# Two token tiles split by channel halves, value shifts moved from GpSimd to VectorE, and new first and last steps

## The chip, the cores and the metric

One Trainium2 chip, all 8 cores, one program on each with its own data. The cores don't talk to each other. The metric is the time of the slowest core in microseconds. Engines: PE (TensorE), DVE (VectorE), ACT (ScalarE), POOL (GpSimd) and SP, which only issues DMAs.

## What is computed

One hybrid transformer layer for a prompt of 2048 tokens (1024 channels) and for 8 sample tokens with caches. Each core takes 256 prompt tokens as its own (and the others that these look back on) and one sample token.

```
x <- x + gate(c) * W_out( concat_g[ branch_g(h) * silu(gate_path_g) ] ),
h = RMSNorm(x) * (1 + scale(c)) + shift(c),  one combined input projection W_in.
branches: A pooling over windows 2/4/8/16; B dilated attention, 6 heads, 3 dilations, ALiBi;
          C short gated convolution; D window attention, 4 query / 2 key heads, sinks
shift, scale, gate = split(silu(c) @ w_ada + b_ada);   Final RMSNorm, times final_g.
```

Outputs are the normalized rows of prompt and sample and the new cache rows (keys, values, pool and convolution ends).

## The kernel before

Everything is float32, made from three matmuls on the fast format: each operand is split in a high part (ACT, a cast) and a low part (DVE, a subtraction), and `three` adds high x high, high x low and low x high (L708 to L710). A matmul of another kind is a plain float32 one, which the trace shows as two instructions.

**Start.** `strips(j)` (PE, L722) multiplies silu(c) by a 512 column piece of `w_ada`, in two DMA'd halves of 1 MB. `copy_strips` (DVE) moves it out, and `mod_columns(j)` (PE, L731) turns it into columns; j = 0 and 1 are the scale, 2 and 3 the shift, 4 and 5 the gate (`spread`, and `sample_row`, L745, one row of 512 for the sample token). `scale_columns` (DVE) makes `s_col`, the scale times norm_g by channel, out of strips 0 and 1.

**Values.** 11 tiles of tokens go through: `square(i)` (ACT, sum of squares and root), `unit_rows(i)` (DVE, L1321 and L1323), `x_turn(i)` (PE, 8 transposes, L755), `full_part(i)` (DVE, L1332, times `s_col`), `high_part(i)` (ACT, L1067), `low_part(i)` (DVE, L1343), `values(i)` (PE, 24 matmuls against `wv_hi` and `wv_lo`). The weight `w_v` comes in 4 pieces `wv_load(0..3)`; `raw_high` casts each, and the low part of pieces 0 and 1 is made by DVE (`raw_low`, L1365), that of 2 and 3 by POOL (L635). Results go through `v_stage` to `v_dram` in HBM (POOL's queue).

**Projections.** `PROJ` lists 26 tiles of 128 output columns: dk0 dq0 dk1 dq1 dk2 dq2 sk0 sq0 sq1 pu0 pg0 pu1 pg1 and so on. For tile t PE runs one to four groups of 24 matmuls in two PSUM banks in turn, so a group waits until the group two before it has been moved out by ACT or DVE. What moves it out needs `zb`, the shift's column, which DVE takes for each tile first (`shift_column(t)`, L1414 and L1416). DVE's order for tile t is `raw_low(4 + t + 2)` (the low part of the weight two tiles on), `shift_column(t)`, moves, extras. SP loads raw weights into a ring, each load waiting until DVE has split what the buffer held.

After the last dk tile (t = 4) POOL reads the values back from HBM in other orders: 13 DMAs to `v1`, `v4`, `v16`, `svt` and `dec_vn`, all counted on one semaphore, `v_loaded`. Then POOL adds the shift's part `vb` to `svt` (L670 and L672), and, after the dilated attention, to `v1` (`own_values`, L698).

**Attention.** Ten slots: `slot(j)` on each engine, PE with `scores(j)`, `spread_sums` (L882), `turn_probs` (L870), `weigh` (L913), DVE with `weigh_gate` (L1564), `logits` (L1533), `gate_o` (L1575 and L1578). Beside them runs the preparation of `w_out`'s nine pieces k: PE multiplies each by the sample's row (`sample_row_parts`, L926), DVE scales it by the gate (`scale_out`, L1375), ACT and DVE split it one and two slots later. `scale_slot(k)` gives the slot.

**End.** `out_part(b, n, k0, k1)` is the output projection of token block b (128 tokens) and column half n. Between its parts PE runs `sample_out` (L990), which gathers the sample's row from four partition groups into one partition. DVE adds x (`token_half`, L1723; `sample_half` for the sample), ACT squares (L1254), DVE adds the two halves' sums (L1712), ACT takes the root (L1259), DVE inverts it and multiplies by it and by `final_g` (`finish`, L1718), SP stores.

Of the kernel before, what the change touches and what calls it, by code (L numbers as in the profile page):

```python
# [139 lines left out]
def build_program(nc, a):  # L140

    with ExitStack() as ctx:
# [80 lines left out]
        gate_s = lt.put("gate_s", [1, D])  # L223
# [66 lines left out]
        x_s = ep.put("x_s", [1, D])  # L290
        r_s = ep.put("r_s", [1, D])
        junk_o = ep.put("junk_o", [P, D])
        s_part = ep.put("s_part", [P, 256])
# [5 lines left out]
        resid = Plan(svt_at).put("resid", [P, 2, D])  # L299

# [37 lines left out]
        wv_split = sem("wv_split")  # L338
# [30 lines left out]
        row_parts = sem("row_parts")  # L369
        ys_mm = sem("ys_mm")  # L370
# [3 lines left out]
        sq_added = sem("sq_added")  # L374
        fstd_ready = sem("fstd_ready")
# [53 lines left out]
        def split_done(eng, r):  # L429

            if r in (2, 3):
                eng.wait_ge(wv_split, r - 1)
            else:
                eng.wait_ge(raw_split, r + 1 if r < 2 else r - 1)
# [54 lines left out]
        def scale_slot(k):  # L489

            return 1 + k if k < 2 else k
# [39 lines left out]

        V_STORES = {SAMPLE_TILE: 2}
# [6 lines left out]
        def _(sp):  # L539
# [7 lines left out]
            def x_load(i):  # L547
                c0, rows = TILES[TILE_ORDER[i]]
                if i >= 5:
                    sp.wait_ge(h_ready, i - 4)  # L550
                sp.dma_start(x_in[i % 5][0:rows, :], a["x_rows"][c0:c0 + rows, :]).then_inc(x_loaded[i % 5], 16)
# [56 lines left out]
            sp.dma_start(x_s[:], a["x_rows"][SAMPLE0:SAMPLE0 + 1, :]).then_inc(end_loaded, 16)  # L608
            sp.wait_ge(y_ready, 1)
            sp.dma_start(a["y_sample"], r_s[:]).then_inc(out_stored, 16)  # L610
            sp.wait_ge(y_ready, 2)
            sp.dma_start(a["y_prompt"][0:P, :], resid[:, 0, :]).then_inc(out_stored, 16)
            sp.wait_ge(y_ready, 3)
# [6 lines left out]
        def _(pool):  # L620
# [19 lines left out]
            pool.wait_ge(row_done, 2)  # L640
# [15 lines left out]
            for e in range(2):  # L656
# [11 lines left out]
            pool.wait_ge(vb_ready, 1)  # L668
            pool.wait_ge(v_loaded, 16 * 13)
            nc.gpsimd.tensor_tensor(svt[:, 0:5, :], svt[:, 0:5, :], vb[:, 384:512].unsqueeze(1).broadcast_to([P, 5, P]),  # L670
                                    ALU.add).then_inc(v_shifted, 1)
            nc.gpsimd.tensor_tensor(svt[0:64, 5, :], svt[0:64, 5, :], vb[0:64, 384:512], ALU.add).then_inc(v_shifted, 1)  # L672


# [31 lines left out]
        def _(pe):
# [1149 lines left out]
```

## Time and profile before

| | us |
|---|---|
| median of 3 runs | 374.58 (373.61 to 375.04) |
| profiled execution | 373.17, its slowest core's span 371.4 |
| spans of the 8 cores, first to last | 364.2, 370.9, 362.5, 366.4, 371.4, 363.9, 369.3, 367.0 |
| busy in the span of core 4 | PE 333.4, DVE 171.5, ACT 141.2, POOL 32.8 |
| TensorE clock granted, mean by core | 0.970 to 0.980 |

PE is busy for 90% of the span. The time outside the span is 1.8 us. Where no core is named, rows are of core 4, the slowest. The stage of the values runs to about 110 us, the projections to 275, attention to 333, the output to the end.

### The profile page before, as it was taken

How to read it: one execution, taken by the hardware profiler on the slowest of the kernel's cores; microseconds unless marked ns; L12 is line 12 of the kernel's file. 1: busy time of each engine (PE TensorE's matmuls, PEld its weight loads, DVE VectorE, ACT ScalarE, POOL GpSimd, SP SyncE). 2: the span in 40 equal slices, each digit the busy share in tenths (PEclk: the TensorE clock that was granted, in tenths of full speed). 3: DMA queues.
4: the chain of work that ended last, by engine and by line, in shares of the span. 5: the costliest groups of instructions: out<-in, count | busy, mean ns of one | idle time of the engine just before them, and what ended most of it. 6: DMA issues, size and time to landing. Idle time of an engine off the chain costs nothing.

```text
span 371.4 us, 6060 instructions; the slowest of 8 cores (362.5 to 371.4 us)
## 1 busy us (share of the span) xinstructions
PE 333.4 (90%) x2505; PEld 278.7 (75%) x2505; DVE 171.5 (46%) x318; ACT 141.2 (38%) x249; POOL 32.8 (9%) x47
## 2 busy tenths in 40 slices
PE   0576799999999999997999997998999999879992
PEld 0236689777669799997999897967877778657682
DVE  1036737445231131401345744446347788892352
ACT  1217534334131041312334326213436777882231
POOL 0004110010010020008006000010000000200000
PEclk9996899999999999999899998998999999999999
DMA  7999971587731051007995992310301323520002
GB/s 163 287 324 354 307 275 46 165 296 252 277 101 57 2 205 58 0 2 230 302 345 178 67 227 96 115 59 2 112 3 58 116 63 111 178 94 2 2 0 113
DMA packets 18276, 52.40 MB, mean 141 GB/s; under 512 B 2719, under 2 KB 3032, under 8 KB 18120
## 3 DMA queue, kind: packets, MB, share of 16 engines
q1 hardware_dynamic: 15448, 43.35, 36.4%
q0 software_dynamic: 2800, 8.65, 9.0%
q8 instruction: 20, 0.33, 0.4%
q14 instruction: 8, 0.07, 0.1%
HBM read 47.45 MB, written 4.57 MB: 140 GB/s over the span
## 4 chain that ended last, share of the span: by engine, by line
PE 80%; DVE 5%; ACT 5%; DMA 5%; issue 3%; SPq 1%; ACTq 0%; DVEq 0%
PE psum L708 19%; PE psum L709 18%; PE psum L710 18%; PE psum L856 5%; PE psum L913 5%; PE psum L870 4%; DMA x_in<-x_rows 3%; PE psum L722 3%; PE psum L755 2%; DMA w_raw<-w_tiles 1%; PE psum L926 1%; DVE w_lo L1365 1%; DVE x_in L1323 1%; PE psum L882 1%; ACT gate_bc L1056 1%
## 5 line engine op out<-in xcount | busy, mean ns | idle before, releaser
L708 PE MATMUL psum<-h_hi_b,w_hi 128*128 128x260 f32 (+3 forms) x288 | 87.3, 303 | 4.2 <-ACT q L1137 2.3
L709 PE MATMUL psum<-h_lo_b,w_hi 128*128 128x260 f32 (+3 forms) x288 | 86.3, 300 | 0.0
L710 PE MATMUL psum<-h_hi_b,w_lo 128*128 128x260 f32 (+3 forms) x288 | 86.0, 299 | 0.0
L708 PEld LDWEIGHTS psum<-h_hi_b,w_hi 128*128 128x128 f32 x288 | 56.1, 195 | 6.3 <-ACT q L1137 2.5
L709 PEld LDWEIGHTS psum<-h_lo_b,w_hi 128*128 128x128 f32 x288 | 56.2, 195 | 0.0
L710 PEld LDWEIGHTS psum<-h_hi_b,w_lo 128*128 128x128 f32 x288 | 56.2, 195 | 0.0
L1365 DVE TENSOR_TENSOR w_lo<-w_raw,w_hi 128x1024 fp32r<-128x1024 f32 x26 | 32.2, 1242 | 42.1 <-ACT w_hi L1096 32.3
L1096 ACT CAST w_hi<-w_raw 128x1024 fp32r<-128x1024 f32 x26 | 27.1, 1047 | 28.3 <-PE psum L710 16.8
L722 PE MATMUL psum<-ada,c_silu 128*32 128x512 f32 x96 | 15.2, 752 | 10.4 <-DMA ada<-w_ada 10.4
L708 PE MATMUL psum<-wv_hi,h_hi_a 128*128 128x384 f32 x40 | 15.6, 389 | 6.5 <-DVE h_lo_a L1343 5.9
L1183 ACT ACTIVATE lg<-lg,stats 128x1024 f32<-128x1024 f32 (+1 forms) x20 | 19.1, 954 | 4.6 <-DVE stats L1533 4.6
L708 PE MATMUL psum<-wv_hi,h_hi_b 128*128 128x512 f32 (+1 forms) x48 | 20.1, 419 | 0.0
L709 PE MATMUL psum<-wv_lo,h_hi_b 128*128 128x512 f32 (+1 forms) x48 | 18.9, 395 | 0.0
L710 PE MATMUL psum<-wv_hi,h_lo_b 128*128 128x512 f32 (+1 forms) x48 | 18.9, 393 | 0.0
L870 PE MATMUL psum<-consts,lg 128*128 128x128 f32 (+1 forms) x128 | 18.3, 281 | 0.4 <-ACT p_t L1196 0.4
L1198 ACT COPY p_t<-psum 128x1024 f32<-128x1024 f32 x12 | 12.1, 1010 | 13.7 <-PE psum L870 13.7
L1533 DVE CUSTOM_DVE_ANT_0 lg<-psum,consts 128x1024 f32<-128x1024 f32 x12 | 14.2, 1223 | 5.0 <-PE psum L856 5.0
L1056 ACT ACTIVATE gate_bc<-x_in 128x1024 f32<-128x1024 f32 (+1 forms) x11 | 11.6, 1056 | 12.6 <-DMA x_in<-x_rows 12.6
L856 PE MATMUL psum<-kd,q 64*32 64x128 f32 (+4 forms) x216 | 15.2, 364 | 1.0 <-DVE stats L1533 1.0
L870 PEld LDWEIGHTS psum<-consts,lg 128*128 128x128 f32 (+1 forms) x128 | 13.4, 139 | 3.2 <-issue 2.8
L1139 ACT ACTIVATE kd<-psum,zb 128x320 f32<-128x320 f32 (+2 forms) x7 | 3.5, 503 | 31.3 <-PE psum L710 29.9
L722 PEld LDWEIGHTS psum<-ada,c_silu 128*32 128x32 f32 x96 | 2.7, 122 | 16.8 <-issue 12.6
(242 smaller groups left out, 591.3 us busy)
## 6 DMA issues: line engine op xcount, KB each, us to landing
w_raw<-w_tiles SPq DMA_DIRECT2D x26, 512.0 KB, 7.0
ada<-w_ada SPq DMA_DIRECT2D x12, 1024.0 KB, 10.2
x_in<-x_rows SPq DMA_DIRECT2D x10, 512.0 KB, 11.8
w_raw<-w_out SPq DMA_DIRECT2D x9, 512.0 KB, 3.4
consts<-const SPq DMA_DIRECT2D x1, 1947.0 KB, 12.4
v<-v_dram POOLq DMA_DIRECT2D x4, 384.0 KB, 11.3
v<-v_dram POOLq DMA_DIRECT2D x1, 1536.0 KB, 21.7
v_dram<-v_stage POOLq DMA_DIRECT2D x5, 256.0 KB, 3.5
```

The costliest lines, as they stand in the source:

```text
L708: pe.matmul(out, hi, mhi, start=start, stop=False)
L709: pe.matmul(out, hi, mlo, start=False, stop=False)
L710: return pe.matmul(out, lo, mhi, start=False, stop=stop)
L722: m = pe.matmul(psum[32 * c:32 * c + 32, 7 if j < 4 else 6, :], c_silu[:, 4 * r + c, :], ada[ADA_BUF[n]][:, c, :], start=(r == 0), stop=(r ...
L856: m = pe.matmul(psum[r0:r1, b, at:at + k_.shape[-1]], q_, k_, start=True, stop=True)
L870: m = pe.transpose(psum[0:w, 4 + x // 512, x % 512:x % 512 + P], lg[s % 3][:, x:x + w], ident)
L913: m = pe.matmul(o, v, pt, start=(x == 0), stop=(x == last))
L1056: nc.scalar.activation(junk_x[0:rows, :], x_in[i % 5][0:rows, :], ACT.Square, accum_out=small[0:rows, i:i + 1]).then_inc(sumsq, 1)
L1096: nc.scalar.copy(dst, raw).then_inc(raw_hi, 1)
L1183: nc.scalar.activation(lg[s % 3][:, 0:u.width], lg[s % 3][:, 0:u.width], ACT.Exp, scale=-1.0, bias=stats[:, c:c + 1], accum_out=stats[:, c ...
L1365: dve.tensor_tensor(dst, raw, hi.bitcast(F32), ALU.subtract).then_inc(raw_split, 1)
L1533: dve.tensor_tensor_reduce(out=lg[s % 3][:, 0:u.width], in0=src, in1=u.off, scale=u.slope, scalar=neg_sink[:, u.head:u.head + 1] if u.swa ...
```

## The change

It has five parts.

1. **Start in halves.** Tiles 0 and 1 are scaled, cast, subtracted in two halves of 4 channel blocks (`full_half`, `high_half`, `low_half`). `scale_columns(x)` makes half of `s_col` from one strip. PE starts `values(0)` with channel blocks 0 to 3 when the first half is there, does `mod_columns(1)` after block 1, and waits for the second half at block 4; `x_turn(2)` moves into `values(1)`. SP loads pieces 0 and 1 of `w_v` ahead of strip 1's two megabytes. The low parts of pieces 2 and 3 go from POOL to DVE.
2. **Sample rows on four groups of partitions.** The gate row is made by four narrow matmuls (`sample_gate`) in place of two, and everything of the sample's row stays on 4 x 32 partitions to its end: `sample_out` is gone, `sample_squares` (one matmul of one column) sums the squares across.
3. **Value shifts on DVE.** `window_values` (`svt`) comes behind tile sq1, `own_values` (`v1`) in slot 8.
4. **`scale_slot`** is 1, 1, 2, 2, 3, 4, 5, 5, 6 for k = 0 to 8; it was 1 to 8 with 2 twice.
5. **Last half in two quarters.** The last 512 columns of block 1 are projected 256 at a time; `final_g` is multiplied in beforehand into `y_g`, the last sum of squares joins through the root's bias, and ACT and DVE each scale one half at the end.

```diff
 def scale_slot(k):
-    return 1 + k if k < 2 else k
+    return (1, 1, 2, 2, 3, 4, 5, 5, 6)[k]
...
             x_load(0)
+            wv_load(0)
+            wv_load(1)
             ada_load(2)
             ada_load(3)
-            wv_load(0)
-            wv_load(1)
+            wv_load(2)
             x_load(1)
-            wv_load(2)
             wv_load(3)
...
-            for r in range(2, 4):
-                pool.wait_ge(raw_hi, r + 1)
-                k = slice(2 * r, 2 * r + 2)
-                nc.gpsimd.tensor_tensor(wv_lo[:, k, :], wv_far[r - 2][:].rearrange("p (k c) -> p k c", k=2),
-                                        wv_hi[:, k, :].bitcast(F32), ALU.subtract).then_inc(wv_split, 1)
...
+            def sample_gate():
+                for c in range(4):
+                    m = pe.matmul(psum[32 * c:32 * c + 32, 6, 0:256], consts[:, C_SELS:C_SELS + 1].broadcast_to([P, 32]),
+                                  mod[:, 256 * c:256 * c + 256], start=True, stop=True)
+                m.then_inc(row_done, 1)
...
+            def sample_squares():
+                pe.wait_ge(sq_done, 1)
+                pe.matmul(psum[:, 7, 256:257], consts[:, C_ONE:C_ONE + 1].broadcast_to([P, P]), small[:, 40:41],
+                          start=True, stop=True).then_inc(sample_sum, 1)
...
                 out_part(0, 1, 0, 7)
                 spread_sums(NPAIR - 1)
-                sample_out()
                 weigh(NPAIR - 1)
                 out_part(1, 0, 0, 7)
+                sample_squares()
...
-                out_part(1, 1, 0, Y)
+                out_part(1, 1, 0, Y, 0, 256)
+                pe.wait_ge(res_ready, 2)
+                out_part(1, 1, 0, Y, 256, 512)
...
+            def window_values():
+                dve.wait_ge(v_loaded, 16 * 13)
+                dve.tensor_tensor(svt[:, 0:5, :], svt[:, 0:5, :], vb[:, 384:512].unsqueeze(1).broadcast_to([P, 5, P]),
+                                  ALU.add).then_inc(v_shifted, 1)
+                dve.tensor_tensor(svt[0:64, 5, :], svt[0:64, 5, :], vb[0:64, 384:512], ALU.add).then_inc(v_shifted, 1)
...
                 if t == 0:
                     raw_low(4 + 2)
+                if t == last_tile("sq"):
+                    window_values()
```

VectorE's list in the projections, tiles sq1 (its `zb` is the last row with `consts`), pu0 and pg0. Before:

```order
L1414 TENSOR_TENSOR zb_52<-psum,consts_49 128x1 [waits group_done]
L1365 TENSOR_TENSOR w_lo2_108<-w_raw2_125,w_hi2_107 128x1024 [waits group_done,raw_hi]
L1416 COPY zb_52<-psum 128x1 [waits group_done]
L1452 TENSOR_SCALAR z_u_101<-psum,zb_52 128x264 [waits zb_ready,group_done]
L1365 TENSOR_TENSOR w_lo0_68<-w_raw3_126,w_hi0_66 128x1024 [waits group_done,raw_hi]
```

And of the changed kernel:

```order
L1460 TENSOR_TENSOR zb_52<-psum,consts_49 128x1 [waits group_done]
L1586 TENSOR_TENSOR svt_122<-svt_122,vb_118 128x640 [waits v_loaded]
L1588 TENSOR_TENSOR svt_122<-svt_122,vb_118 64x128
L1400 TENSOR_TENSOR w_lo2_108<-w_raw2_125,w_hi2_107 128x1024 [waits group_done,raw_hi]
L1462 COPY zb_52<-psum 128x1 [waits group_done]
L1498 TENSOR_SCALAR z_u_101<-psum,zb_52 128x264 [waits zb_ready,group_done]
```

Two additions, the first with a wait on `v_loaded`, now stand ahead of the weight's low part and of pu0's `zb`.

VectorE's list at the start, from the first strip's columns on (`wv_far0` is piece 2 of `w_v`, `h_lo_a` the low part of a token tile). Before:

```order
L1321 RECIPROCAL small_51<-small_51 128x1 [waits std_ready,strip_copied]
L1323 TENSOR_SCALAR x_in0_78<-x_in0_78,small_51 128x1024 [waits dve_link]
L1295 COPY strip_rows0_88<-psum 128x512 [waits mod_mm,strip_half]
L1365 TENSOR_TENSOR wv_lo_75<-w_raw0_64,wv_hi_74 128x1024 [waits raw_hi]
L1308 TENSOR_TENSOR s_col_91<-psum,mod_cols_90 128x16 [waits mod_mm]
L1309 SCALAR_TENSOR_TENSOR s_col_91<-s_col_91,mod_cols_90 128x16 [waits dve_link]
L1332 TENSOR_TENSOR x_in0_78<-psum,s_col_91 128x1024 [waits xt_done,dve_link]
L1343 TENSOR_TENSOR h_lo_a_61<-x_in0_78,h_hi_a_60 128x8x128 [waits hi_ready]
```

And of the changed kernel:

```order
L1358 TENSOR_SCALAR x_in0_78<-x_in0_78,small_51 128x1024 [waits dve_link]
L1400 TENSOR_TENSOR wv_lo_75<-w_raw0_64,wv_hi_74 128x1024 [waits raw_hi]
L1335 TENSOR_TENSOR x_in0_78<-psum,s_col_91 128x512 [waits xt_done]
L1343 TENSOR_TENSOR h_lo_a_61<-x_in0_78,h_hi_a_60 128x4x128 [waits hi_ready]
L1400 TENSOR_TENSOR wv_lo_75<-w_raw1_65,wv_hi_74 128x1024 [waits raw_hi]
L1313 COPY strip_rows0_88<-psum 128x512 [waits mod_mm,strip_half]
L1400 TENSOR_TENSOR wv_lo_75<-wv_far0_72,wv_hi_74 128x1024 [waits raw_hi]
L1327 TENSOR_TENSOR s_col_91<-psum,mod_cols_90 128x8 [waits mod_mm]
L1328 SCALAR_TENSOR_TENSOR s_col_91<-s_col_91,mod_cols_90 128x8 [waits dve_link]
L1335 TENSOR_TENSOR x_in0_78<-psum,s_col_91 128x512 [waits xt_done,dve_link]
L1343 TENSOR_TENSOR h_lo_a_61<-x_in0_78,h_hi_a_60 128x4x128 [waits hi_ready]
```

The first half of the token tile now comes ahead of the second strip's copy, and three pieces of `w_v` are split before the second half.

## Rows read from the trace of the kernel before

**Rows 1.** The page's head.

```profile
span 371.4 us, 6060 instructions; the slowest of 8 cores (362.5 to 371.4 us)
```

**Rows 2.** Windows: us, then busy by engine (instructions), PEclk, DMA share, GB/s.

```profile
50.00:110.00 60.00, 60.00 (x341) 45.22 (x340) 27.98 (x38) 23.27 (x38) 4.85 (x9) 1.00 0.55 193
```

**Rows 3.** PE's timeline: start, length, line, operation, [idle before <- releaser].

```profile
21.58 3.63 PE L722 MATMUL psum<-ada,c_silu 128*32 128x512 f32 x16
26.03 1.05 PE L731 MATMUL psum<-consts,strip_rows 128*128 128x2 f32 x8 [0.82 <-DVE strip_rows L1295]
...
41.99 0.58 PE L708 MATMUL psum<-wv_hi,h_hi_a 128*128 128x384 f32 x1 [1.83 <-DVE h_lo_a L1343]
...
48.64 0.42 PE L708 MATMUL psum<-wv_hi,h_hi_a 128*128 128x384 f32 x1
```

**Rows 4.** The tile w_raw, DMAs of w_v pieces 0 and 1: issue and landing.

```profile
L556 SPq DMA_DIRECT2D w_raw<-w_v x2: 765/2424/4082, 6.3 to 10.4; - x2
...
DMA to landing us min/median/max: 15.6/17.1/18.5
```

**Rows 5.** DVE's timeline at the start, unit_rows of tiles 2 and 3.

```profile
35.66 2.80 DVE L1323 TENSOR_SCALAR x_in<-x_in,small 128x1024 f32<-128x1024 f32 x1
...
42.28 0.75 DVE L1323 TENSOR_SCALAR x_in<-x_in,small 128x1024 f32<-128x1024 f32 x1
```

**Rows 6.** DVE's timeline in the projections, while PE works on pu0.

```profile
189.02 1.23 DVE L1365 TENSOR_TENSOR w_lo<-w_raw,w_hi 128x1024 fp32r<-128x1024 f32 x1 [1.81 <-ACT w_hi L1096]
190.16 0.15 DVE L1416 COPY zb<-psum 128x1 f32<-128x1 f32 x1
```

**Rows 7.** POOL's timeline, the read back of the values and the first addition.

```profile
167.03 4.79 POOL L649 DMA_DIRECT2D v<-v_dram  x7 [34.16 <-PE psum L710]
...
197.71 1.57 POOL L670 TENSOR_TENSOR svt<-svt,vb 128x640 f32<-128x640 f32 x1 [22.45 <-DMA dec_vn<-v_dram]
```

**Rows 8.** Timelines of ACT (moving out pu0) and PE (first matmul of pg0).

```profile
190.41 0.48 ACT L1139 ACTIVATE z_u<-psum,zb 128x264 f32<-128x264 f32 x1 [1.42 <-DVE zb L1416]
...
192.56 0.28 PE L708 MATMUL psum<-h_hi_b,w_hi 128*128 128x260 f32 x1
```

**Rows 9.** Windows, as rows 2, while the values are read back.

```profile
190.00:195.00 5.00, 5.00 (x44) 5.00 (x43) 1.91 (x4) 1.58 (x3) 0.00 (x0) 1.00 1.01 365
```

**Rows 10.** Chain of waits, PE after an idle of 2.25 us.

```profile
175.47 0.66 PE psum L708
...
178.79 0.16 PE psum L709
```

**Rows 11.** Core 6: span and clock, POOL's addition, DVE's zb of pg0.

```profile
core 6: 369.3 us, clock 0.978
...
200.92 1.57 POOL L670 TENSOR_TENSOR svt<-svt,vb 128x640 f32<-128x640 f32 x1 [24.70 <-DMA dec_vn<-v_dram]
...
194.99 0.16 DVE L1416 COPY zb<-psum 128x1 f32<-128x1 f32 x1 [0.51 <-PE psum L710]
```

**Rows 12.** Chain of waits (sample_row), PE's timeline (sample_row_parts, same shape as sample_gate).

```profile
128.62 1.82 PE psum L745 x4
...
301.79 0.64 PE L926 MATMUL psum<-w_raw,y_t 128*32 128x256 f32 x8
```

**Rows 13.** PE's timeline at the end of attention and in the output.

```profile
325.13 1.24 PE L913 MATMUL psum<-p_t,svt 128*64 128x128 f32 x16 [1.40 <-ACT p_t L1196]
...
330.47 1.24 PE L913 MATMUL psum<-p_t,svt 128*64 128x128 f32 x16 [0.96 <-DVE gate_r L1564]
...
346.26 1.89 PE L990 MATMUL psum<-s_part,consts 128*1 128x256 f32 x8
```

**Rows 14.** DVE's timeline, the contended gate_o and the last block.

```profile
320.87 1.69 DVE L1578 SCALAR_TENSOR_TENSOR y_t<-gates,vb_small,y_t 128x128 f32<-128x128 f32 x1
...
364.86 0.69 DVE L1723 TENSOR_TENSOR resid<-psum,x_own 128x512 f32<-128x512 f32 x1 [3.33 <-PE psum L710]
...
367.05 1.28 DVE L1718 SCALAR_TENSOR_TENSOR resid<-resid,small,final_g 128x1024 f32<-128x1024 f32 x1
```

More of the change, by code:

```diff
@@ L530, in half, with halves @@
             return slice(512 * (j % 2), 512 * (j % 2) + 512)
+        HALVED = 2
+        def halves(i, x=1):
+            return i + min(i, HALVED) + x + (i < HALVED)
         V_STORES = {SAMPLE_TILE: 2}
@@ L761, in values @@
                 w = groups[i][3]
-                pe.wait_ge(h_ready, i + 1)
+                pe.wait_ge(h_ready, halves(i, 0 if i < HALVED else 1))
                 if i >= 2:
@@ L766, in values @@
                 for k in range(KD):
-                    if i == 0 and k == 4:
+                    if i == 0 and k == 2:
+                        mod_columns(1)
+                    if i == 0 and k == 6:
                         x_turn(1)
+                    if i == 1 and k == 4:
+                        x_turn(2)
+                    if i < HALVED and k == 4:
+                        pe.wait_ge(h_ready, halves(i))
                     if i == 0 and k % 2 == 0:
@@ L1036, in _ @@
                     spread_shift()
-                    for j in range(4, 6):
-                        sample_row(j)
+                    sample_gate()
                 if t == POOL_AT:
@@ L1067, in high_part, with high_half @@
                 nc.scalar.copy(h_cols(1, c0, c0 + rows), hf(i)).then_inc(hi_ready, 1)
+            def high_half(i, x):
+                c0, rows = TILES[TILE_ORDER[i]]
+                act.wait_ge(hf_ready, halves(i, x))
+                k = slice(4 * x, 4 * x + 4)
+                nc.scalar.copy(h_cols(1, c0, c0 + rows)[:, k, :], hf(i)[:, k, :]).then_inc(hi_ready, 1)
             def raw_high(r):
@@ L1253, in square_half, with quarter, square_quarter @@
                 act.wait_ge(res_ready, n + 1)
-                nc.scalar.activation(junk_o[0:rows, half(n)], src, ACT.Square,
+                nc.scalar.activation(junk_o[0:rows, half(n + 1)], src, ACT.Square,
                                      accum_out=small[0:rows, at:at + 1]).then_inc(sq_done, 1)
+            def quarter(x):
+                return slice(512 + 256 * x, 768 + 256 * x)
+            def square_quarter(n, x, at):
+                act.wait_ge(res_ready, n + 1)
+                nc.scalar.activation(junk_o[:, quarter(x)], resid[:, 1, quarter(x)], ACT.Square,
+                                     accum_out=small[:, at:at + 1]).then_inc(sq_done, 1)
@@ L1268, in _ @@
-            root(1, P, 36)
-            for n in range(2):
-                square_half(4 + n, P, resid[:, 1, half(n)], 34 + n)
-            root(2, P, 37)
+            act.wait_ge(res_ready, 1)
+            nc.scalar.activation(junk_o[:, 0:256], r_s[:], ACT.Square, accum_out=small[:, 40:41]).then_inc(sq_done, 1)
+            split_high(3)
+            act.wait_ge(sample_sum, 1)
+            nc.scalar.activation(small[:, 44:45], psum[:, 7, 256:257], ACT.Sqrt, scale=1.0 / (32 * D),
+                                 bias=eps).then_inc(fstd_ready, 1)
@@ new lines, in _ @@
+            for n in range(2):
+                square_half(1 + n, P, resid[:, 0, half(n)], 32 + n)
+            root(1, P, 36)
+            square_half(3, P, resid[:, 1, half(0)], 34)
+            square_quarter(4, 0, 35)
+            square_quarter(5, 1, 37)
+            act.wait_ge(sq_done, 6)
+            act.wait_ge(root_bias, 1)
+            nc.scalar.activation(small[:, 39:40], small[:, 37:38], ACT.Sqrt, scale=1.0 / D, bias=small[:, 38:39]).then_inc(
+                fstd_ready, 1)
+            act.wait_ge(y_scaled, 1)
@@ L1273, in _ @@
+            nc.scalar.activation(resid[:, 1, 512:1024], y_g[:, 512:1024], ACT.Identity, scale=small[:, 39:40]).then_inc(
+                y_ready, 1)
         @block.vector
@@ L1652, in slot @@
                     split_low(0)
+                    own_values()
                 if j == PDIL + 3:
```

219 lines of the change are left out of this document (118 added, 101 removed).

## The prediction

> **What bounds the kernel now.** I read the page's head first [rows 1], then windows of each stage, then the timelines around each edit, and the DVE list of both kernels, since it is DVE that gets most of the moved work. PE is the bound: in the values' stage it is busy for all of 60 us [rows 2], and so it goes on, but for about 20 us of start, few idles of 1 to 2 us in the projections, four at the end of attention, and a tail of some 6 us behind the last matmul. So an edit pays only if it removes work of PE or an idle of PE, and costs only if it makes PE idle. I make the sum on core 4, whose span of 371.4 is the whole's, and then look at which core ends last after the change.
>
> **Start, in halves.** The last thing needed before PE runs without a break is the start of values(2), at 48.64 on core 4 [rows 3]. After the change `w_v` pieces 0 and 1 pass strip 1's two megabytes, so strip 1's second half lands when piece 1 landed before: 10.4 + 15.6 = 26.0 [rows 4]. From there the chain is: 8 strip matmuls, half of 3.63, to 27.9 [rows 3]; six slow matmuls of values(0) at 0.32, to 29.9; mod_columns(1) at 1.05, to 30.9 [rows 3]; on DVE and ACT the scale's second half (0.4), full half (0.65), high half (0.6), low half (0.7), all half of whole rows, to 33.3; square(1), 1.5, and unit_rows(1), 0.9, to 35.1, raw_low(3) 1.2, x_turn(1) beside it; the two halves of tile 1 to 38.4, where values(1) starts, against 41.99 before. Then unit_rows(2) and (3), x_turn(2), full, high and low part of tile 2, to 45.7. That is 2.9 us ahead of 48.64. Part of it is that POOL no longer works at the same time as DVE: unit_rows(2) took 2.80 before, where the same instruction takes 0.75 [rows 5]. But on core 4 values(1) also ran its first ten matmuls at the 1.2 GHz level after an idle of 1.83 (0.58 at 41.99) [rows 3], worth some 1.6, and after the change PE idles 1.5, 0.6, 1.0 and 1.3 us in pieces on the way, so it may be slow again. Bounds 1.3 and 2.9; I take 2.4, nearer the upper since no single idle is longer than 1.8. From there on PE has no gaps to 173 us, and the gain is carried along.
>
> **Sample's gate.** sample_row took 1.82 on PE. The four narrow matmuls have the shape of sample_row_parts, 0.64 for four [rows 12]. Gain 1.2, on PE's path. Nothing hides it.
>
> **Value shifts on DVE, the part that costs.** `window_values` waits on DVE for the count of all 13 read backs. The lists show what is queued behind it: the weight's low part and pu0's `zb`. ACT moves pu0's first group out only when `zb` is there [rows 8], and PE's pg0 needs that bank. Before, POOL took this wait: issued from 167.03, the last read back landed at 197.7, after POOL had waited 22.45 [rows 7], while DVE's `zb` for pu0 was done at 190.3 [rows 6] and pg0 started at 192.56 [rows 8]. After: landing 197.7, two additions about 1.0 (an estimate between 0.69 for 512 and 1.23 for 1024 columns), low part 1.15 and `zb` 0.15 [rows 6], ACT 0.5 [rows 8], hand-overs 0.2, so pg0 starts at 200.7. PE idles 8.1 us on core 4. Two corrections. The DMA engines are full there, 365 GB/s at a share of 1.01 [rows 9], and one weight load of 0.52 MB, released by DVE at 190.2 before, can't start while DVE waits: 0.52 / 365 gives 1.4 us that the read backs win. Bounds 0 and 1.4; I take 1.4. And PE comes back at the 1.2 GHz level: after an idle of 2.25 us ten matmuls took from 175.47 to 178.79 where the next takes 0.16 [rows 10], so 3.3 in place of 1.6, a cost of 1.7. Net loss on core 4: 8.4.
>
> The Trainium skill, "DMA: Bandwidth & Descriptors", section "Queues, rings and completion order", says that each DMA engine takes the queues that have work in turn. By that rule POOL's queue has the engines to itself once SP's is empty, and the credit would be the whole 1.4; without it the sum below would end 1.4 higher, at 378.0. Nothing else in the sum hangs on it.
>
> On other cores it is worse. Core 6 ends at 369.3, its read back is complete at 200.9, and its `zb` for pg0, which comes with the end of that tile's 24 matmuls, 3.0 after their start, stands at 194.99 [rows 11]. So pg0 started at 192.0 and would start at 200.9 + 3.0 = 203.9: 11.9, or 12.2 with both corrections. Core 6 becomes the last: 369.3 + 12.2 = 381.5, core 4 379.8.
>
> `own_values` on DVE in slot 8 costs about 0.95 there, beside `raw_low` and `scale_out` that have left the slot (2.3 together), so nothing on the path.
>
> **Attention's end.** The w_out pieces move up by up to two slots. DVE then does three of them (3.6) in slots 3, 4 and 5. Slot 4 does so before without PE waiting. From slot 7 PE idled 1.40 and 0.96 [rows 13], and then twice a little under 0.5, each behind DVE or ACT. The first comes behind a `gate_o` of 1.69 (its others take 0.45) that ran while POOL added `own_values` [rows 14]; the others stand behind DVE's list in the last slots, which gets 1.2 to 2.4 shorter per slot. What remains of the first is ACT's copy, about 0.7. Gain 3.3 - 1.0 = 2.3; bounds 1.0 and 3.3.
>
> **Output.** `sample_out` takes PE 1.89 [rows 13] and goes. It covered DVE's weigh_gate (0.3 and a hand-over), so 0.4 comes back as an idle, and `sample_squares` adds about 0.2. Gain 1.2.
>
> **Last quarter.** Before, from the last matmul on: residual 0.69 from 364.86, square, sum, root, inverse, product 1.28 to 368.33 [rows 14], so 3.5. After, on 256 columns: residual 0.4, square 0.55, no sum, root 0.3, inverse 0.2, then ACT and DVE side by side on 512 columns each, 0.65: 2.25 with hand-overs. Gain 1.25, less 0.25, an estimate, for 54 short matmuls in place of 27 long ones. Net 1.0. The Identity on ACT needs no new table load as far as the trace goes: after the roots of the values the first Identity runs without one.
>
> **Sum.** Gains on any core: 2.4 + 1.2 + 2.3 + 1.2 + 1.0 = 8.1. Core 6: 381.5 - 8.1 = 373.4; core 4: 379.8 - 8.1 = 371.7. The slowest is at 373.4, 2.0 above 371.4. The profiled execution took 373.17, 1.4 under the median of the runs, 374.58; I put the 2.0 on the median: **376.6 us**. A measurement of this kernel can tell about 0.5%, 1.9 us, from no change, so this lies on that bound, slightly slower.
>
> **Rivals.**
>
> *A. The landing on core 6 is an accident of this execution.* Core 4 landed its read backs 30.7 us after the first issue [rows 7]; core 6 came 3.2 later than core 4, though it is the faster core by its span. If all are like core 4, the net loss of 8.4 and the gains of 8.1 cancel: 374.9, no change. For it: core 4, and its landing is 3.2 us ahead of core 6's. Against: the slowest of eight is always an extreme one.
>
> *B. The start gains little and nothing comes back to the read backs.* 376.6 + 1.4 + 1.1 (start 1.3) + 1.3 (attention's end 1.0) = 380.4. For it: four idles on the way of tile 1.
>
> *C. Faster.* The price of the wait is the landing's time, one to one. It decides at a landing 2.0 us earlier than taken on the slowest core: below that the change gains. Should the read backs win all the DMA time that SP leaves while DVE waits, and land 4 us earlier, it gives 372.6; with the full start and end gains, 371.
>
> *D. PE doesn't wait for it.* If the DMAs were in before DVE comes to the wait, all the gains would stand: 374.58 - 8.1 = 366.5. Against: on core 4 DVE is through even with pu0's `zb`, which stands behind the wait after the change, 7.4 us before the landing [rows 6, 7], and on core 6 the gap is wider [rows 11].
>
> **How the numbers follow.** Forecast 0.42, A 0.30, B 0.14, C 0.10, D 0.04. Two in ten outside: C's far end and D below, B's far end above, so 372.5 to 380.3. Within 0.5% (372.7 to 376.45) lie A and a part of the forecast: 0.38. Faster: C and D, 0.13. Slower: the rest, 0.49.
>
> **What would show it.** In the profile after: DVE idle some 10 us behind sq1, released by a DMA from v_dram; PE idle 7 to 11 us before pg0, slow for 3 us after; values(2) near 46 us; no POOL work but DMAs; the four idles before the output down to one; under 2.5 us from the last matmul to the last store's issue. The forecast is wrong if PE's idle before pg0 is under 5 us, or if values(2) starts after 48.

## The result

| | before | changed |
|---|---|---|
| median, us | 374.1 (371.86 to 375.04, 4 runs) | 377.05 (375.74 to 378.86, 4 runs) |
| profiled execution, us | 373.17 | 375.74 |
| span of the slowest core | 371.4 (core 4) | 373.7 (core 2) |
| spans of the 8 cores | 362.5 to 371.4 | 368.3 to 373.7 |
| ratio, 95% interval | 1 | 1.010 (1.006 to 1.014) |

The change makes the kernel 1% slower. The forecast was 376.6. A second comparison (e5 below) gave 1.011 (1.003 to 1.019). A program on eight cores has a second, slower state in some executions, with a lower clock on part of the cores; the ratios leave those out, and the table below leaves out e3, two of whose profiled cores were in it.

The page's head of the changed kernel, as [rows 1]:

```profile
span 373.7 us, 6120 instructions; the slowest of 8 cores (368.3 to 373.7 us)
PE 332.6 (89%) x2530; PEld 281.5 (75%) x2530; DVE 169.9 (45%) x329; ACT 141.1 (38%) x252; POOL 23.3 (6%) x42
```

PE is as busy as before (333.4), though the change removed some 3 us of its work: time at the slow clock took their place. PE's timeline, core 2, as [rows 3] and [rows 13]:

```profile
38.41 0.44 PE L694 MATMUL psum<-wv_hi,h_hi_a 128*128 128x384 f32 x1 [1.11 <-DVE h_lo_a L1343]
...
45.50 0.45 PE L694 MATMUL psum<-wv_hi,h_hi_a 128*128 128x384 f32 x1 [0.89 <-DVE h_lo_a L1378]
...
196.13 0.56 PE L694 MATMUL psum<-h_hi_b,w_hi 128*128 128x260 f32 x1 [7.28 <-ACT z_u L1132]
...
327.60 0.63 PE L863 MATMUL psum<-consts,lg 128*128 128x128 f32 x4 [0.61 <-ACT p_t L1197]
...
335.56 1.24 PE L906 MATMUL psum<-p_t,svt 128*64 128x128 f32 x16 [1.25 <-DVE gate_r L1624]
...
338.20 0.63 PE L863 MATMUL psum<-consts,lg 128*128 128x128 f32 x4 [0.45 <-ACT p_t L1197]
...
351.19 1.24 PE L906 MATMUL psum<-p_t,svt 128*64 128x128 f32 x16 [0.49 <-DVE gate_r L1624]
```

And core 0, whose PE has the longest idle:

```profile
195.30 0.56 PE L694 MATMUL psum<-h_hi_b,w_hi 128*128 128x260 f32 x1 [10.67 <-ACT z_u L1132]
```

The row names ACT's moving out of `z_u`, but that waits in turn for `zb`, and `zb` stands behind VectorE's wait. VectorE's timeline, core 2, as [rows 6]:

```profile
193.14 0.82 DVE L1586 TENSOR_TENSOR svt<-svt,vb 128x640 f32<-128x640 f32 x1 [9.80 <-DMA dec_vn<-v_dram]
193.88 0.28 DVE L1588 TENSOR_TENSOR svt<-svt,vb 64x128 f32<-64x128 f32 x1
194.09 1.21 DVE L1400 TENSOR_TENSOR w_lo<-w_raw,w_hi 128x1024 fp32r<-128x1024 f32 x1
195.22 0.14 DVE L1462 COPY zb<-psum 128x1 f32<-128x1 f32 x1
```

and POOL's, whose first read back is issued 4 us earlier than in [rows 7]:

```profile
163.41 4.81 POOL L650 DMA_DIRECT2D v<-v_dram  x7 [34.84 <-PE psum L696]
```

From the addition's start (193.14) to pg0's first matmul (196.13) it is 2.99 us; the sum had 3.0. All eight cores have this 2.99. So pg0 starts at the landing plus 3.0, and what PE could have done earlier is waited away. Before pg0, PE idles 7.1 to 10.7 us (mean of the eight cores 8.75); in the kernel before no core idles there.

The output, engine by engine (PE's last matmul, then DVE, SP), as [rows 14]:

```profile
367.98 0.28 PE L696 MATMUL psum<-wo_hi,y_lo 128*128 128x256 f32 x1
```
```profile
368.30 0.42 DVE L1787 TENSOR_TENSOR resid<-psum,x_own 128x256 f32<-128x256 f32 x1 [1.56 <-PE psum L696]
...
370.01 0.49 DVE L1822 TENSOR_SCALAR resid<-y_g,small 128x512 f32<-128x512 f32 x1
```
```profile
370.70 0.33 SPq L620 DMA_DIRECT2D y_prompt<-resid  x1
```

From the last matmul's start to the last store it is 2.72 us, on every core. Before it was 3.95, here on core 4:

```profile
364.42 0.40 PE L710 MATMUL psum<-wo_hi,y_lo 128*128 128x512 f32 x1
```
```profile
368.37 0.35 SPq L614 DMA_DIRECT2D y_prompt<-resid  x1
```

**Where the time went.** One core tells too little, since the cores differ by up to 9 us. The table has means over the eight cores of each profiled execution, in us, worked out from the timelines: the start of values(2); the first read back's issue; from there to the first scores that wait for `stats` (near 280); from there to PE's last matmul; the mean span; the slowest core's span. Kernels e1 to e12 are those of the next section.

| | values(2) | read backs | to scores | to last matmul | mean span | slowest |
|---|---|---|---|---|---|---|
| before | 46.9 | 165.4 | 109.3 | 85.2 | 366.9 | 371.4 |
| changed | 45.0 | 162.7 | 120.2 | 82.9 | 371.6 | 373.7 |
| changed again (e5) | 45.5 | 163.6 | 118.6 | 82.9 | 370.9 | 372.7 |
| e1 additions late | 44.4 | 162.0 | 106.9 | 83.2 | 357.8 | 359.8 |
| e10 the same again | 46.0 | 163.3 | 108.4 | 83.1 | 360.6 | 366.3 |
| e2 before, additions on VectorE | 46.7 | 165.3 | 119.2 | 85.2 | 376.7 | 381.3 |
| e4 additions on POOL | 45.2 | 162.9 | 108.4 | 82.9 | 360.0 | 365.8 |
| e9 one tile later | 45.5 | 163.3 | 117.0 | 83.4 | 369.5 | 373.0 |
| e6 no start | 47.6 | 165.7 | 108.4 | 83.4 | 363.6 | 367.3 |
| e7 no ends | 45.6 | 164.6 | 107.2 | 83.9 | 362.8 | 365.6 |
| e8 old slots | 46.0 | 163.9 | 107.3 | 84.7 | 361.6 | 368.2 |
| e11 own_values late | 45.3 | 163.5 | 108.4 | 82.4 | 360.1 | 363.2 |
| e12 and sums earlier | 45.7 | 163.6 | 108.9 | 81.9 | 360.2 | 364.8 |

The loss stands in one column. From the read backs to the scores the changed kernel needs 9 to 11 us more than before; every other stage is shorter. The mean span grows by 4.0 to 4.7, the slowest core's by only 1.3 to 2.3.

### The profile page after: what moved, and what is told of

It is laid out like the page before. It is cut to its first block, busy times and chain, and to the rows that moved or that the text cites. A ratio compares the mean times of both kernels' runs of the same rounds, so it can differ in the third digit from the quotient of the medians.

```text
span 373.7 us, 6120 instructions; the slowest of 8 cores (368.3 to 373.7 us)
## 1 busy us (share of the span) xinstructions
PE 332.6 (89%) x2530; PEld 281.5 (75%) x2530; DVE 169.9 (45%) x329; ACT 141.1 (38%) x252; POOL 23.3 (6%) x42
## 4 chain that ended last, share of the span: by engine, by line
PE 69%; DMA 12%; DVE 5%; ACT 5%; issue 4%; POOL 2%; SPq 1%; ACTq 0%; POOLq 0%; DVEq 0%
PE psum L694 17%; PE psum L695 16%; PE psum L696 16%; DMA dec_vn<-v_dram 6%; DMA ada<-w_ada 5%; PE psum L849 4%; PE psum L906 4%; PE psum L863 3%; PE psum L708 3%; PE psum L743 2%; DMA w_raw<-w_tiles 2%; DVE w_lo L1400 1%; POOL v L650 1%; ACT w_hi L1093 1%; PE psum L717 1%
## 5 line engine op out<-in xcount | busy, mean ns | idle before, releaser
L694 PE MATMUL psum<-h_hi_b,w_hi 128*128 128x260 f32 (+3 forms) x288 | 88.6, 308 | 10.7 <-ACT z_u L1132 7.3
L695 PE MATMUL psum<-h_lo_b,w_hi 128*128 128x260 f32 (+3 forms) x288 | 87.5, 304 | 0.0
L696 PE MATMUL psum<-h_hi_b,w_lo 128*128 128x260 f32 (+3 forms) x288 | 87.4, 303 | 0.0
L694 PEld LDWEIGHTS psum<-h_hi_b,w_hi 128*128 128x128 f32 x288 | 57.6, 200 | 12.6 <-DVE w_lo L1400 7.5
L695 PEld LDWEIGHTS psum<-h_lo_b,w_hi 128*128 128x128 f32 x288 | 57.6, 200 | 0.0
L696 PEld LDWEIGHTS psum<-h_hi_b,w_lo 128*128 128x128 f32 x288 | 57.6, 200 | 0.0
L708 PEld LDWEIGHTS psum<-ada,c_silu 128*32 128x32 f32 x96 | 2.5, 119 | 18.8 <-issue 12.2
L694 PE MATMUL psum<-wo_hi,y_hi 128*128 128x512 f32 (+1 forms) x45 | 16.0, 356 | 0.0
L696 PE MATMUL psum<-wo_hi,y_lo 128*128 128x512 f32 (+1 forms) x45 | 15.7, 349 | 0.0
## 6 DMA issues: line engine op xcount, KB each, us to landing
consts<-const SPq DMA_DIRECT2D x1, 1947.0 KB, 12.2
```

The lines of the kernel that those rows point to most:

```text
L694: pe.matmul(out, hi, mhi, start=start, stop=False)
L695: pe.matmul(out, hi, mlo, start=False, stop=False)
L696: return pe.matmul(out, lo, mhi, start=False, stop=stop)
L708: m = pe.matmul(psum[32 * c:32 * c + 32, 7 if j < 4 else 6, :], c_silu[:, 4 * r + c, :], ada[ADA_BUF[n]][:, c, :], start=(r == 0), stop=(r ...
```

## Experiments

**Theory:** the whole loss is VectorE's in-order wait behind sq1, and the other four parts are worth what the sum said. **Rivals:** the wait only hides another that is due at the same point; the other parts gain little; the price is the return at the slow clock and not the idle's length.

**e1, the additions later.** All else as in the changed kernel.

```diff
-                if t == last_tile("sq"):
+                if t == last_tile("pg"):
                     window_values()
```

> The changed kernel with one line moved: window_values stands behind pg1 on VectorE instead of behind sq1, three tiles of about 5 us later. My theory, that the wait for the read backs is the whole loss: in the changed kernel's trace core 2, the slowest, idled 7.28 us on PE before pg0 and came back at the slow clock for another 1.7 (19 instructions in the 5 us from 195, where 34 would fit into the 3.87 us that PE was busy; 15 x 0.114). Both go: 9.0 off the median of 377.05, so 368.0, range 366.5 to 369.0, with no PE idle over 1 us between 176 and 230. Rival, the wait only shows up elsewhere: the weights of the tiles behind (split by VectorE, DMA'd beside the read backs) are late as well, PE idles again before pu1 or pg1, and less than 5 us are gained: 372 or more.

Measured: 0.977 of before (0.968 to 0.986). No idle above 0.4 us is left between 176 and 216 on any core. VectorE, core 7, in the changed order:

```profile
199.57 0.16 DVE L1462 COPY zb<-psum 128x1 f32<-128x1 f32 x1
199.65 0.81 DVE L1586 TENSOR_TENSOR svt<-svt,vb 128x640 f32<-128x640 f32 x1
200.38 0.28 DVE L1588 TENSOR_TENSOR svt<-svt,vb 64x128 f32<-64x128 f32 x1
```

The addition has no wait before it. Nothing else was late behind sq1, so the first rival falls. The stage from read backs to scores is 10 to 13 us shorter than in the changed kernel (108.4 and 106.9 against 120.2 and 118.6). The place is four tiles behind sq1, though the expectation says three.

**e2, the move alone.** The kernel of before, with this and nothing else:

```diff
-            pool.wait_ge(v_loaded, 16 * 13)
-            nc.gpsimd.tensor_tensor(svt[:, 0:5, :], ...
...
+                if t == last_tile("sq"):
+                    window_values()
```

> The kernel of before with one part of the change alone: window_values on VectorE behind sq1, nothing else. Theory, the wait's price stands apart from the gains: the read backs are issued about 4 us later than in the changed kernel, as is everything on PE, so the wait costs the same as there, an idle of 7 to 12 us before pg0 and 1.7 of slow clock: 374.1 + 9.0 to 12.2 = 383 to 386. The difference to the changed kernel (377.05) is then the worth of the other four parts, 6 to 9 us. Rival, the other parts gained little (under 3 us): this kernel ends within 3 us of the changed one, 377 to 380.

Measured: the one execution that counts took 383.11, where five of before on that chip have a median of 372.5 (370.9 to 374.4): 10.6 more. One execution gives no interval. PE's timeline, core 0 and then core 2:

```profile
199.09 0.56 PE L703 MATMUL psum<-h_hi_b,w_hi 128*128 128x260 f32 x1 [10.23 <-ACT z_u L1130]
```
```profile
198.55 0.56 PE L703 MATMUL psum<-h_hi_b,w_hi 128*128 128x260 f32 x1 [6.63 <-ACT z_u L1130]
```

The mean idle is 8.0, and the stage is 9.9 longer than before (119.2 against 109.3), which leaves 1.9 for the slow clock. The move alone costs 10, the changed kernel loses 1% or some 4: the other parts gain about 6. e10 gives the same from the other side, below.

**e3, the five that are needed come first.** The wait stays behind sq1, but covers `svt` alone, whose read backs are issued ahead of the others (PE's own wait is then for the other eight).

```diff
+            sv_load(svt[:, 0:3, :], win[HA:SAME].rearrange("(b q) c -> q b c", q=P))
...
             dil = v_dram[:, 0:384]
...
-                dve.wait_ge(v_loaded, 16 * 13)
+                dve.wait_ge(sv_loaded, 16 * 5)
```

> The changed kernel with window_values kept behind sq1, but its five read backs (svt, 0.39 MB of 3.7 MB) issued first and counted on a semaphore of their own, on which alone VectorE waits. Theory, the price is the landing of the last of 13: the five land within 10 us of their issue, about 172, before VectorE comes to them at 182, and PE doesn't wait before pg0; 368.0 as with the additions moved late. Rival, the DMA engines work on all read backs side by side, so the five land only a few us ahead of the last (issue + 20 to 28): PE still waits 2 us or more, 371 to 376.

Measured: 0.979 (0.971 to 0.987). The tile `svt` and VectorE's timeline, core 4:

```profile
DMA to landing us min/median/max: 7.3/7.6/13.7
```
```profile
181.07 0.15 DVE L1464 TENSOR_TENSOR zb<-psum,consts 128x1 f32<-128x1 f32 x1
181.14 0.82 DVE L1590 TENSOR_TENSOR svt<-svt,vb 128x640 f32<-128x640 f32 x1
```

In the changed kernel, where the five were issued behind seven larger ones, the same tile has, on core 0:

```profile
DMA to landing us min/median/max: 3.1/21.2/21.8
```

The line also counts a later store out of `svt`, which took 13.7 in the first and 3.1 in the second; the five read backs alone took 7.3 to 8.3 and 21.1 to 21.8. Same engine, same place in the list, no wait. So the place behind sq1 isn't wrong in itself: the wait covered eight read backs that the additions don't use, and the five that they do use were issued behind seven of them. The order is what counts here. On core 0 of the changed kernel the five had landed by 190.7, and the last of all 13, `dec_vn`, landed at 192.3, so a wait for the five alone, in the old order, would have ended only 1.6 earlier.

**e4, the additions back on POOL,** all else changed.

> The changed kernel with window_values alone taken back to POOL, behind the 13 read backs, as before; all else changed. Theory, the place of the wait matters and the engine of the additions doesn't: POOL waits there, and its two additions (1.57 and 1.44 beside VectorE) only stretch one or two VectorE instructions by half a us, which PE doesn't notice: within 0.7 us of the kernel with the additions late on VectorE, so about 368. Rival, POOL's additions hold up VectorE at a point where PE needs it: 1 us or more slower than that kernel.

Measured: 0.981 (0.968 to 0.993); stage by stage the table can't tell it from e10. POOL and VectorE, core 4:

```profile
195.97 1.56 POOL L670 TENSOR_TENSOR svt<-svt,vb 128x640 f32<-128x640 f32 x1 [22.42 <-DMA dec_vn<-v_dram]
```
```profile
196.69 1.92 DVE L1406 TENSOR_TENSOR w_lo<-w_raw,w_hi 128x1024 fp32r<-128x1024 f32 x1 [2.88 <-ACT w_hi L1099]
```

The `w_lo` beside POOL's addition takes 1.92 instead of 1.23, and has slack for it; only core 1 shows an idle, of 0.48. POOL waited 22 us without cost, since only DMA issues stand behind it. VectorE waited 10.5 in e2 (mean of its cores) at a price of 10.

**e5, the changed kernel again.**

> The changed kernel as it is, once more, beside the kernels that leave one part out. What it settles: between 205 and 225 us its trace shows a granted clock of 0.81 on all eight cores, some 3.5 us of PE time, where the kernel with the additions late (e1_shift_late) shows 1.00. Theory, the 0.81 belongs to that one execution: here it is gone or elsewhere, and the loss behind sq1 is the idle (7 to 11) and 1.5 to 2.5 of half clock. Rival, it follows from PE's stop and start on all cores together: it is there again, 10 to 20 us behind pg0, and is part of the price of the wait. The time against before: 1.005 to 1.014 again.

Measured: 1.011 (1.003 to 1.019), PE idles 7.0 to 10.2 before pg0 (mean 9.5). Windows of core 2 in the first execution (columns as in [rows 2]), and of core 7 in this one:

```profile
195.00:200.00 5.00, 3.87 (x19) 3.90 (x20) 2.08 (x4) 1.48 (x3) 3.12 (x5) 0.54 0.62 79
205.00:210.00 5.00, 5.00 (x41) 5.00 (x41) 3.16 (x11) 1.42 (x2) 0.00 (x0) 0.90 1.14 71
210.00:215.00 5.00, 5.00 (x39) 5.00 (x38) 3.46 (x11) 2.01 (x5) 0.00 (x0) 0.81 0.86 221
```
```profile
195.00:200.00 5.00, 2.49 (x11) 2.52 (x12) 3.46 (x6) 1.48 (x3) 3.33 (x5) 0.50 0.44 130
205.00:210.00 5.00, 5.00 (x43) 5.00 (x43) 3.09 (x9) 1.62 (x3) 0.00 (x0) 1.00 0.91 120
210.00:215.00 5.00, 5.00 (x43) 5.00 (x42) 4.58 (x13) 1.66 (x4) 0.00 (x0) 1.00 0.75 202
```

The half clock behind pg0 is in both, the 0.81 only in the first; e2 and e9, which stop in the same way, don't have it either. So I don't count it to the price. From pg0 to the tile near 235 the first execution takes 40.1 and this one 39.0 (means), which makes up 1.2 of the 1.6 by which the two differ in that stage (120.2 and 118.6).

What the return at the slow clock costs can be read between pg0 and that tile, where nothing else makes PE wait in this execution. PE, core 7 of this execution:

```profile
197.51 0.56 PE L694 MATMUL psum<-h_hi_b,w_hi 128*128 128x260 f32 x1 [7.02 <-ACT z_u L1132]
```
```profile
235.86 0.39 PE L694 MATMUL psum<-h_hi_b,w_hi 128*128 128x264 f32 x1 [1.62 <-ACT gates L1134]
```

It is 38.35 here, and 38.95 in the mean of the eight cores. e1 has 36.74 on every core, so the return costs 2.2 (1.6 to 2.8 by core). In e2 it is 38.98, against 37.02 on every core of before: 2.0.

**e9, one tile later,** behind pu0 instead of sq1.

> The changed kernel with window_values one tile later, behind pu0 instead of behind sq1. Theory, the wait is priced one to one from the moment at which its tile's work would have been due: with the additions out of the way (e1_shift_late, core 7) the zb of pu0 comes at 185.3 and that of pg0 at 190.8, so the point of arrival moves 5.5 later and the idle on PE shrinks by up to 5.5, from 7 to 10.7 to 1.5 to 5.2, and stands before pu1 instead of pg0: 5 to 5.5 off the changed kernel's 377, 371.5 to 373, 0.995 of before. Rival, most of the loss is the return at the slow clock and not the idle's length: any stop costs nearly the same, under 3 us gained, 1.003 or more.

Measured: 1.005 (1.002 to 1.008). VectorE and PE, core 2:

```profile
196.85 0.82 DVE L1586 TENSOR_TENSOR svt<-svt,vb 128x640 f32<-128x640 f32 x1 [7.68 <-DMA dec_vn<-v_dram]
```
```profile
201.04 0.59 PE L694 MATMUL psum<-h_hi_b,w_hi 128*128 128x264 f32 x1 [6.57 <-ACT gates L1134]
```

The idle is 4.2 to 7.3 (mean 6.6), 2.9 less than in e5, not 5.5 less. VectorE's own wait shrank by 4.3 (12.0 to 7.7, means of eight). Two things took back the rest. The last landing came 1.8 later: from the first issue to the addition 31.3, against 29.4 (again means). And behind sq1 PE still had work in hand for 2.5 us when VectorE stopped (a wait of 12.0, an idle of 9.5), behind pu0 only for 1.1 (7.7 and 6.6).

By its numbers this is what the rival had said: under 3 us gained, 1.003 or more. Its mechanism is still not the right one. From where pg0 stands in the list to the tile near 235 e9 takes 45.5, 8.8 more than e1, and 6.6 of that is the idle: the return costs 2.1. So at mean idles of 6.6, 8.0 and 9.5 us (e9, e2, e5) the return costs 2.1, 2.0 and 2.2, and the rest of the price in this stretch is the idle itself. Of the 2.9 less of idle the stage shows only 1.6 (117.0 and 118.6), since e9's cores lost 1.5 more at the slow clock near 250, which varies from one execution to the next, as the last section shows.

**e6, e7, e8: one part undone each,** from e1. e6 has the start of before, e7 the sample's rows, `sample_out` and the last half of before, e8 this:

```diff
-            return (1, 1, 2, 2, 3, 4, 5, 5, 6)[k]
+            return 1 + k if k < 2 else k
```

> e1_shift_late with the start undone: whole tiles 0 and 1, w_v behind strip 1, low parts of pieces 2 and 3 on POOL; the other parts of the change stand. My prediction's term for the start is 2.4 (bounds 1.3 to 2.9): 2.4 slower than e1_shift_late, whose fast runs stood at 0.977 of before, so 0.984, and values(2) starts near 48 instead of 45.5. Rival, the start is worth more than its idle because PE also leaves the slow clock earlier: before lost 8 to 12 us to clocks below full in all its cores' spans, e1_shift_late 2 to 8: then 4 us or more, 0.988.

> e1_shift_late with the sample's rows, sample_out and the last half as in before. My prediction's terms are 1.2 for the sample's gate, 1.2 for the output, 1.0 for the last quarter: 3.4 slower than e1_shift_late, 0.986 of before. The traces so far make it 1.2, 1.2 (1.89 less an idle of 0.49 and 0.2) and 1.23. Rival, a part of it lies beside other work: under 2 us.

> e1_shift_late with scale_slot as in before (1 to 8), nothing else. My prediction's term was 2.3 for this and the quiet POOL, four idles in the last slots down to one. In the changed kernel's trace they are 0.61, 1.25 and 0.45 against 1.40, 0.96, 0.45 and 0.46. Theory now: the new slots take away what they were to, but own_values (0.95 on VectorE ahead of weigh_gate) puts 1.25 back; with the old slots VectorE has a whole-piece scale and a low part more in the last slots, PE's idles grow to 3.3 or more, so 1.0 to 2.3 slower than e1_shift_late. Rival, the slots' order is worth nothing: within 0.3, and the idles are the same.

Measured: 0.989 (0.984 to 0.994), 0.987 (0.981 to 0.993), 0.987 (0.980 to 0.994). Against 0.977 for e1 each seems worth 1%, but e1 was timed beside another run of before, and its repeat (e10) gave 0.986 (0.981 to 0.991). The times can't size the parts one by one. The stages can: e6's values(2) starts at 47.6, and the three kernels without the halves have a mean of 47.0, the ten with them 45.4 (e3 left out), so 1.6. e7 has 1.2 more behind the last matmul (3.95 against 2.72) and 0.8 more on the way to it (83.9 against 83.1). e8 has 1.6 more on the way to the last matmul (84.7 against 83.1). On four of its cores it is only 1.1; the other four show a spell at half clock behind the idle of 1.82. PE, core 3 of e8, where the changed kernel has 1.25 in place of the 1.82:

```profile
323.50 0.77 PE L906 MATMUL psum<-p_t,svt 128*64 128x128 f32 x10 [1.82 <-DVE gate_r L1624]
...
326.15 0.63 PE L863 MATMUL psum<-consts,lg 128*128 128x128 f32 x4 [0.45 <-ACT p_t L1197]
327.23 0.47 PE L694 MATMUL psum<-wo_hi,y_hi 128*128 128x512 f32 x1 [0.46 <-DVE y_lo L1683]
```

**e10, e11, e12: a better version.** e10 is e1 again. e11 moves `own_values` to the last slot, e12 also spreads the last sums earlier:

```diff
                 invert_sums(j - 1)
+                if j == NPAIR:
+                    own_values()
...
-                out_part(0, 1, 0, 7)
+                out_part(0, 1, 0, 6)
                 spread_sums(NPAIR - 1)
+                out_part(0, 1, 6, 7)
```

> The same kernel as e1_shift_late, beside the next two, which differ from it by less than 1%. Theory: 0.977 of before again (e1's fast runs), range 0.972 to 0.984. The kernels with a part undone stood at 0.987 to 0.989, so 0.984 or more here would mean that those parts are worth less than 1 us each.

> e1_shift_late with own_values moved from slot 8 to the last slot, behind the inversion of the sums, where VectorE is idle for 5.6 us. Theory: PE's idle of 1.26 before the weighing of slot 9 stands behind weigh_gate, which stands behind own_values' 0.95; it shrinks to about 0.3: 0.9 faster than e1_shift_late (0.0025). Rival, ACT's copy of the probabilities is due just behind, so PE waits on it instead and under 0.4 is gained; or the store of dv_own comes too late and VectorE's last section waits for it, slower by 1.

> e11_own_late and, on PE, the sums of the last slot spread one weight piece earlier (after pieces 0 to 5 of out_part(0, 1) instead of 0 to 6), so that three matmuls of 0.23 stand between it and the weighing that waits for weigh_gate, in the place that sample_out had. Theory: the idle of 0.48 there goes, with e11's 0.9: 1.4 faster than e1_shift_late, 0.973 of before. Rival, weigh_gate is then held up by the sample's residual on VectorE (0.85) or by gate_o: the idle stays.

Measured: 0.986 (0.981 to 0.991), 0.983 (0.978 to 0.988), 0.979 (0.974 to 0.984), with medians of 367.14, 365.74, 364.63 on the same chip. The steps of 1.4 and 1.1 lie inside the intervals; the stage before the last matmul shrinks by 0.7 and 0.5, and the idles, 0.9 and 0.5 shorter, point the same way. PE, core 4 of e11, the weighing that waited 1.26 before:

```profile
323.97 1.24 PE L906 MATMUL psum<-p_t,svt 128*64 128x128 f32 x16 [0.39 <-DVE gate_r L1624]
```

and core 2 of e12, where the last weighing, which waited 0.49, has no idle:

```profile
334.22 0.44 PE L875 MATMUL psum<-consts,stats 128*64 128x128 f32 x4
...
335.47 1.24 PE L906 MATMUL psum<-p_t,svt 128*64 128x128 f32 x16
```

e12 beats both kernels, by 2.1% and about 3%.

e10 also measures the four other parts together, once the wait is out of the way. Over all cores of all executions that the ratios count, its mean span is 360.7, that of before beside it 367.1: 6.4 less.

## Why the prediction was right, and where it wasn't

The time was right (376.6, measured 377.05, range 372.5 to 380.3), and so was the mechanism: DVE idle some 10 us (9.7 to 13.6), released by the DMA of `dec_vn`; PE idle 7 to 11 before pg0; slow for a while behind it. Several terms were off, and partly in ways that made up for each other, so that the total is this close is in part luck. Point by point:

- **Value shifts, right in the main.** The chain from landing to pg0 was 2.99 for 3.0. The return at the slow clock cost 2.0 to 2.2 for 1.7. The read backs' credit: from first issue to addition it is 30.4 before and 30.5 in e4, where VectorE isn't held, and 29.1, 29.4 and 28.5 in the changed kernel, e5 and e2: 1.0 to 1.9, for 1.4. The whole stage cost 9.9 in e2, and 10.6 in e5 against the mean of 108.0 of the eight kernels without the wait that have stage figures (e1, e4, e6, e7, e8, e10, e11, e12). The forecast's net loss of 8.4 to 12.2 encloses it. The Trainium skill, "DMA: Bandwidth & Descriptors", section "Queues, rings and completion order", has each engine take the queues with work in turn; a credit of 1.0 to 1.9 agrees with it, but no run here isolates the cause of the credit.
- **"Core 6 becomes the last", luck either way.** In the profiled execution its landing took 27.7 us, where it took 33.0 before, and it ended first, at 368.3 and not 373.4; core 2, the fastest before (362.5), ended last. In the four executions of the changed kernel core 6 ended at 368.3, 375.2, 372.3 and 376.8, last in two of them, and core 2 was last in the other two. Before, too, another core is last from one execution to the next. So the late landing was an accident of one execution, as rival A had it, and adding the price to one core of one trace can't say how the slowest of eight ends. Core 4's 371.8, for 371.7, is luck in the same way. What is firm is the mean over the cores, 4.0 to 4.7 longer.
- **What I had not seen: the moment of arrival.** Some cores reach sq1 late because PE idles before dq2 ([rows 10], 2.25 and slow behind it), others don't, and it changes from execution to execution. In the changed kernel core 0 came to the wait at 178.7 and waited 13.6; core 2 came at 183.3 and waited 9.8. The lead of 4.6 shrank to 0.8.
- **Start, 2.4, too large.** values(2) near 46: 45.50 on core 2; on the latest core 46.5 instead of 49.2. The mean gain over the cores is 1.6: cores whose strips come early had less to win.
- **Gate, 1.2.** `sample_gate` takes 0.64 for 1.82, as predicted, but from values(2) to the read backs only 0.9 is won (118.7, mean of the three kernels with `sample_row`, against 117.8, mean of the ten with `sample_gate`). PE idles near 137, before ACT has moved `kd` out, in all of them, 0 to 2.1 us by core; the means are 0.4 with `sample_row` and 0.7 with `sample_gate`. "Gain 1.2, nothing hides it" left out this wait.
- **Attention's end, 2.3, too large.** "The four idles down to one" didn't happen. There are five, 0.27, 0.61, 0.22, 1.25 and 0.45, 2.8 for 3.3. The 1.25 is longer than the 0.96 that stood there and comes behind `own_values`, "about 0.95 there, nothing on the path": it is on the path, since `weigh_gate` is next in VectorE's list. e11 moves it, and the idle falls by 0.9 to 0.39. From the first scores to the third weighing against `svt` it is 58.55 us instead of 59.98, so the gain is 1.4. Of this 0.43 was in no term: one more piece of `w_out` is multiplied ahead of the scores, where PE waits for `stats` anyway, and that wait falls from 0.95 to 0.52.
- **Output, 1.2, too large.** The idle in `sample_out`'s place is 0.49, for 0.4, and 1.3 is won there. But from that weighing on to the last matmul the output takes 16.8 us, for 16.3, with `sample_squares` and the two quarters in it. e7 sets this part at 0.8.
- **Last quarter, 1.0.** 3.95 became 2.72, 1.23 for 1.25; the 0.25 for short matmuls was nothing: in the rows of the output they start 0.118 apart, the long ones 0.233. The sign "under 2.5" holds only from the last matmul's end (2.44), not from its start.

So the gains came to about 6 (1.6 + 0.9 + 1.4 + 0.8 + 1.2) instead of 8.1, as e10's 6.4 says too. With the price of 10 to 12 that gives the mean loss of 4 to 5, where the forecast had 0.3 on core 4 and 4.1 on core 6. On the slowest core, which alone sets the time, 2.95 of it showed. Rival B's two small gains (start 1.3, attention's end 1.0) were nearer than the forecast's; its third part, nothing back from the read backs, was not.

## What to carry over

Before a wait moves to another engine, list what is queued behind it there: here the additions took 1.1 us and the place of their wait cost 10, while four tiles further down the list they were free. Issue first what the early instruction reads, and let its wait cover only that. A lead that PE wins between the issue of a transfer and its landing is waited away; one won ahead of the issue is kept, since the landing moves with it (the changed kernel issues 2.7 us earlier than before and its last read back lands 3.8 earlier, means of eight). And don't forecast the slowest of eight cores from which one was slowest in one trace.

## What the runs showed of the hardware

**The same idle costs 0, 1.5 or 3.0 us.** Near 250 PE idles 1.58, and then has the same work to the scores, in every kernel of the table. PE's timeline, core 7 of e1, and core 3 of e10, the same program:

```profile
248.62 0.70 PE L814 MATMUL psum<-sum_a,pool_w 128*128 128x257 f32 x2 [1.58 <-ACT gates L1134]
...
271.13 2.53 PE L849 MATMUL psum<-kd,q 64*128 64x256 f32 x36 [0.51 <-DVE stats L1579]
```
```profile
252.06 0.70 PE L814 MATMUL psum<-sum_a,pool_w 128*128 128x257 f32 x2 [1.58 <-ACT gates L1134]
...
277.58 2.53 PE L849 MATMUL psum<-kd,q 64*128 64x256 f32 x36 [0.52 <-DVE stats L1579]
```

22.51 us in one and 25.52 in the other; other cores take 24.03, and in all kernels of the table the cores fall on these three values within 0.1. A window of the second (first fence) shows the granted clock at half (1.2 GHz), one of the first at full:

```profile
255.00:260.00 5.00, 5.00 (x25) 5.00 (x24) 0.00 (x0) 0.00 (x0) 0.00 (x0) 0.50 0.00 0
```
```profile
250.00:255.00 5.00, 4.94 (x41) 4.86 (x41) 1.13 (x2) 0.90 (x3) 0.00 (x0) 1.00 0.01 3
```

What decides between them stays open. It makes up 0.9 of the 1.5 in the column to the scores (106.9 and 108.4) by which e1 and e10, the same program, differ, and it is a reason to compare stages over all cores rather than one core's span.

**Eight cores at once at 0.81** between 205 and 225 in one execution of the changed kernel, behind a stop of all eight, and not in e5, e2 and e9 with such a stop. Its cause wasn't found.

**A stop of 6.6 to 9.5 us costs 2.0 to 2.2 us more on the return,** at all three lengths seen (e9, e2, e5). The granted clock is 0.50 in the window right behind it (e5 above), and full some us later.
